# The MLP in units of 1024 hidden columns by one tile of 512 positions

### Which function is being tuned?

```python
def rmsnorm(x, g):
    return x * rsqrt(mean(x * x, axis=-1) + 1e-6) * g

def channel_mlp(h, w1, w2):            # w1 1024 x 4096, w2 4096 x 1024
    return square(relu(h @ w1)) @ w2

for i in range(4):
    x = x + mixer[i % 3](rmsnorm(x, norm_mix[i]))
    x = x + channel_mlp(rmsnorm(x, norm_mlp[i]), m_w1[i], m_w2[i])
return rmsnorm(x, norm_final)
```

### Which lines change?

The MLP now has 16 units of 1024 hidden columns (two slots of w1, two of w2) and one tile. A unit has 64 matmuls of w1 into eight banks, and its second product sums eight matmuls in one bank where it summed four, so VectorE adds to x 8 times for 64 matmuls and not for 32. `m_aT` is doubled in size. The four slots of a quarter are all released in the unit of the last tile. GpSimd's loads go w1, w1, w2, w2. The sums of squares for the MLP's norm are moved: in layers 0 and 3 that of tile 0 goes ahead of the mixer's last load of weights, and that of tile 1 behind the load of the MLP's first w1 slot; in layer 1 that of tile 1 goes behind two w1 loads. The statistics matmul of tile 1 comes later in mixer A, those of tiles 2 and 3 stand behind the second products of units 0 and 1.

```diff
-UNITS = [(2 * q + e, 2 * p + j) for q in range(4) for p in range(2) for e in range(2) for j in range(2)]
+UNITS = [(q, tt) for q in range(4) for tt in range(4)]
...
     def pe_w2(pe, l, i):
-        fb, tt = UNITS[i]
+
+        q, tt = UNITS[i]
         for dc in range(KC):
             bk = pe_take(pe, ("w2", l, i, dc))
-            pe.wait_ge(("w", "w2", l, fb))
-            pe.wait_ge(("aT", l, i, 3))
-            w = w_slot(("w2", l, fb), 4)
-            for fc in range(4):
-                mm = pe.e.matmul(bk[:], lhsT=w[:, fc, dc * 128:(dc + 1) * 128], rhs=m_aT[i % 2][:, fc, :],
-                                 start=(fc == 0), stop=(fc == 3))
-            keys = [("w2", l, i, dc)] + ([("w_used", ("w2", l, fb))] if tt == 3 and dc == 7 else [])
+            for fc in range(8):
+                use = ("w2", l, 2 * q + fc // 4)
+                pe.wait_ge(("w", *use))
+                pe.wait_ge(("aT", l, i, fc))
+                mm = pe.e.matmul(bk[:], lhsT=w_slot(use, 4)[:, fc % 4, dc * 128:(dc + 1) * 128], rhs=m_aT[i % 2][:, fc, :],
+                                 start=(fc == 0), stop=(fc == 7))
+            keys = [("w2", l, i, dc)] + ([("w_used", ("w2", l, 2 * q + h)) for h in range(2)] if tt == 3 and dc == 7 else [])
             mm.then_inc(*up("banks", *keys))
...
-        for i in range(32):
-            if first <= i + 1 < 32:
+        for i in range(16):
+            if first <= i + 1 < 16:
                 pe_w1(pe, l, i + 1)
-            if i in (2, 3):
-                pe_stat_sum(pe, ("m", l, i))
-            if i in (29, 30):
-                pe_stat_sum(pe, ("n", l + 1, i - 29) if l < 3 else ("f", 3, i - 29))
+            if i in (13, 15):
+                pe_stat_sum(pe, ("n", l + 1, (i - 13) // 2) if l < 3 else ("f", 3, (i - 13) // 2))
             pe_w2(pe, l, i)
+            if i in (0, 1):
+                pe_stat_sum(pe, ("m", l, i + 2))
...
     def dve_mlp(dve, l):
...
-            if i in (30, 31):
-                dve_after(dve, l, i - 30)
+            if i == 0:
+                dve_prep(dve, l, 3)
+            if i in (14, 15):
+                dve_after(dve, l, i - 14)
             for dc in range(KC):
-                dve_add(dve, ("w2", l, i, dc), dc, tt, xv(l, fb))
+                dve_add(dve, ("w2", l, i, dc), dc, tt, xv(l, q))
...
     def pool_mlp(pool, l):
-        for fb in range(8):
-            load(pool, ("w1", l, fb), dram["m_w1"][l, fb])
-            if fb == 1 and l == 2:
-                sum_squares(pool, ("m", l, 0))
-                sum_squares(pool, ("m", l, 1))
-            if fb == 2:
-                sum_squares(pool, ("m", l, 2))
-                sum_squares(pool, ("m", l, 3))
-            load(pool, ("w2", l, fb), dram["m_w2"][l, fb])
+        for q in range(4):
+            for h in range(2):
+                load(pool, ("w1", l, 2 * q + h), dram["m_w1"][l, 2 * q + h])
+                if (q, h) == (0, 0) and l % 3 == 0:
+                    sum_squares(pool, ("m", l, 1))
+                if (q, h) == (0, 1) and l == 1:
+                    sum_squares(pool, ("m", l, 1))
+                if (q, h) == (0, 1) and l == 2:
+                    sum_squares(pool, ("m", l, 0))
+                    sum_squares(pool, ("m", l, 1))
+                if (q, h) == (1, 0):
+                    sum_squares(pool, ("m", l, 2))
+                    sum_squares(pool, ("m", l, 3))
+            for h in range(2):
+                load(pool, ("w2", l, 2 * q + h), dram["m_w2"][l, 2 * q + h])
...
     def pool_mixer_a(pool, l):
...
-        sum_squares(pool, ("m", l, 0))
-        sum_squares(pool, ("m", l, 1))
+                    if (dp, h) == (3, 0) and tt == 3:
+                        sum_squares(pool, ("m", l, 0))
```

More of the change, by code:

```diff
@@ L184, with xv @@
 NT = 4
-UNITS = [(2 * q + e, 2 * p + j) for q in range(4) for p in range(2) for e in range(2) for j in range(2)]
+UNITS = [(q, tt) for q in range(4) for tt in range(4)]
 S = 512 * NT
 PHASES = ("a0", "m0", "b1", "m1", "c2", "m2", "a3", "m3")
-def xv(l, fb=None):
-    return 9 * l + (1 if fb is None else 2 + fb)
+def xv(l, q=None):
+    return 5 * l + (1 if q is None else 2 + q)
 def build_program():
@@ L251, in build_program @@
         m_rs01 = sb("m_rs01", (128, 2, 512), F32, ph)
-        m_aT = [sb(f"m_aT{i}", (128, 4, 512), BF16, ph) for i in range(2)]
+        m_aT0 = sb("m_aT0", (128, 8, 512), BF16, ph)
         m_rl = [sb(f"m_rl{i}", (128, 512), F32, ph) for i in range(2)]
@@ L255, in build_program @@
         m_rs23 = sb("m_rs23", (128, 2, 512), F32, ph)
+        m_aT = [m_aT0, sb("m_aT1", (128, 8, 512), BF16, ph)]
     m_rstd = [m_rs01[:, 0, :], m_rs01[:, 1, :], m_rs23[:, 0, :], m_rs23[:, 1, :]]
@@ L324, in before @@
             return ("x", 7, 3, xv(l))
-        return ("x", 7, 3, xv(l - 1, 7)) if l else None
+        return ("x", 7, 3, xv(l - 1, 3)) if l else None
     def pe_take(pe, use, among=None):
@@ L346, in pe_stat_sum, with pe_w1 @@
         pe.e.matmul(bk[:], lhsT=onesm[:], rhs=sqb[slot(sq_ring, (k, 7))][:], start=True, stop=True).then_inc(*up("stat_mm", ("sq_taken", k, 7), ("stat", k)))
-    def pe_w1(pe, l, i):
-        fb, tt = UNITS[i]
-        for fc in range(4):
+    def pe_w1(pe, l, i, lo=0, hi=8):
+        q, tt = UNITS[i]
+        for fc in range(lo, hi):
+            use = ("w1", l, 2 * q + fc // 4)
             bk = pe_take(pe, ("w1", l, i, fc))
-            pe.wait_ge(("w", "w1", l, fb))
+            pe.wait_ge(("w", *use))
@@ L353, in pe_w1 @@
             pe.wait_ge(("mh", l, tt, 7))
-            w = w_slot(("w1", l, fb), 8)
+            w = w_slot(use, 8)
             for kc in range(KC):
-                mm = pe.e.matmul(bk[:], lhsT=w[:, kc, fc * 128:(fc + 1) * 128], rhs=h_all[tt][:, kc, :],
+                mm = pe.e.matmul(bk[:], lhsT=w[:, kc, fc % 4 * 128:(fc % 4 + 1) * 128], rhs=h_all[tt][:, kc, :],
                                  start=(kc == 0), stop=(kc == 7))
-            keys = [("w1", l, i, fc)] + ([("w_used", ("w1", l, fb))] if tt == 3 and fc == 3 else [])
+            keys = [("w1", l, i, fc)] + ([("w_used", use)] if tt == 3 and fc % 4 == 3 else [])
@@ L372, in pe_w2 @@
             mm.then_inc(*up("banks", *keys))
     def pe_mlp(pe, l):
-        first = 2 if l == 2 else 0
+        first = 1 if l == 2 else 0
         if first == 0:
             pe_w1(pe, l, 0)
-        for i in range(32):
-            if first <= i + 1 < 32:
+        for i in range(16):
+            if first <= i + 1 < 16:
                 pe_w1(pe, l, i + 1)
-            if i in (2, 3):
-                pe_stat_sum(pe, ("m", l, i))
-            if i in (29, 30):
-                pe_stat_sum(pe, ("n", l + 1, i - 29) if l < 3 else ("f", 3, i - 29))
+            if i in (13, 15):
+                pe_stat_sum(pe, ("n", l + 1, (i - 13) // 2) if l < 3 else ("f", 3, (i - 13) // 2))
@@ L454, in o_part @@
                     pe_stat_sum(pe, ("n", l, tt + 2))
-                if tt == 3 and dc in (4, 6):
-                    pe_stat_sum(pe, ("m", l, dc // 2 - 2))
+                if tt == 3 and dc in (4, 7):
+                    pe_stat_sum(pe, ("m", l, dc // 7))
         if l == 0:
@@ L606, in pe_mixer_c @@
         back01(1)
-        pe_w1(pe, l, 0)
+        pe_w1(pe, l, 0, 0, 4)
         pe_stat_sum(pe, ("m", l, 0))
         back(2)
-        pe_w1(pe, l, 1)
+        pe_w1(pe, l, 0, 4, 8)
         pe_stat_sum(pe, ("m", l, 1))
@@ L652, in act_prep_inv, with act_w1 @@
         act_inv(act, ("m", l, tt), m_rstd[tt], mlp_free(l) if tt < 2 else ("cent", 3, 7) if l == 2 else None)
-    def act_w1(act, l, i):
-        for fc in range(4):
+    def act_w1(act, l, i, lo=0, hi=8):
+        for fc in range(lo, hi):
             act.wait_ge(("rl", l, i, fc))
-            act.wait_ge(("w2", l, i - 2, 7) if i > 1 else None)
+            act.wait_ge(("w2", l, i - 2, 7) if i > 1 else ("cent", 3, 7) if l == 2 and i == 1 else None)
             act.e.activation(out=m_aT[i % 2][:, fc, :], in_=m_rl[fc % 2][:], func=AF.Square).then_inc(*up("hidden", ("aT", l, i, fc)))
     def act_mlp(act, l):
-        first = 2 if l == 2 else 0
+        first = 1 if l == 2 else 0
         if first == 0:
             act_w1(act, l, 0)
-        for i in range(32):
-            if first <= i + 1 < 32:
+        for i in range(16):
+            if i == 0:
+                act_prep_squares(act, l, 2)
+            if first <= i + 1 < 16:
                 act_w1(act, l, i + 1)
[L667 to L674, removed]
+            if i == 0:
+                act_prep_squares(act, l, 3)
+            if i in (0, 1):
+                act_prep_inv(act, l, i + 2)
+            if i in (13, 15):
+                act_norm_inv(act, ("n", l + 1, (i - 13) // 2) if l < 3 else ("f", 3, (i - 13) // 2))
+            if i in (12, 13):
+                act_squares(act, ("n", l + 1, i - 12) if l < 3 else ("f", 3, i - 12), i - 12, xv(l, 3))
         if l < 3:
-            act_squares(act, ("n", l + 1, 2), 2, xv(l, 7))
+            act_squares(act, ("n", l + 1, 2), 2, xv(l, 3))
         else:
```

(52 more changed lines are left out.)

### Where does the old version spend its time?

One profiled execution on the slowest core, in us unless ns is written; L12 is line 12 of the kernel. 1 busy time (PEld: TensorE's weight loads), 2 busy tenths in 40 slices (PEclk: granted clock), 3 DMA queues, 4 the chain that ended last, 5 costly groups with the idle time before them and its releaser, 6 DMA issues.

```text
span 3374.5 us, 46098 instructions; the slowest of 8 cores (3359.1 to 3374.5 us)
## 1 busy us (share of the span) xinstructions
PE 3223.8 (96%) x15276; PEld 1507.4 (45%) x15581; DVE 2126.4 (63%) x3101; ACT 980.5 (29%) x1541; POOL 501.5 (15%) x548
## 2 busy tenths in 40 slices
PE   7999999999998899999898799999999999999998
PEld 3444444444443344444355344444444444444443
DVE  5856643656668766665666765556776575466656
ACT  3423322311133331112326531113422232321113
POOL 1121112200023320001222220002101211310001
PEclk8999999999999999999986999999999999999998
DMA  9987986212216632221214121222669879521112
GB/s 178 186 146 132 162 142 112 42 29 51 51 20 103 108 58 38 50 38 26 38 20 82 24 53 26 38 51 38 115 121 165 134 138 150 91 50 32 29 29 100
DMA packets 80052, 269.47 MB, mean 80 GB/s; under 512 B 4688, under 2 KB 6864, under 8 KB 79824
## 3 DMA queue, kind: packets, MB, share of 16 engines
q0 software_dynamic: 68704, 247.49, 42.8%
q1 hardware_dynamic: 11120, 19.01, 1.9%
HBM read 505.57 MB, written 8.39 MB: 152 GB/s over the span
## 4 chain that ended last, share of the span: by engine, by line
PE 89%; DVE 3%; DMA 3%; issue 2%; POOL 2%; ACT 1%; DVEq 0%; POOLq 0%; ACTq 0%; SPq 0%
PE bank L356 26%; PE bank L369 26%; PE bank L429 10%; PE bank L419 9%; PE bank L449 8%; PE bank L544 3%; POOL sqsum L1217 1%; PE bank L486 1%; PE bank L438 1%; DMA a_uT<-a_w_s 1%; DMA ring<-m_w 1%; PE bank L513 1%; PE bank L590 1%; DVE hTp L880 1%; PE bank L557 1%
## 5 line engine op out<-in xcount | busy, mean ns | idle before, releaser
L887 DVE TENSOR_TENSOR xT<-bank,xT 128x512 f32<-128x512 f32 x1152 | 782.5, 689 | 373.9 <-PE bank L449 204.0
L369 PE MATMUL bank<-m_aT,ring 128*128 128x512 bf16 x4016 | 899.5, 379 | 4.2
L658 ACT ACTIVATE m_aT<-m_rl 128x512 bf16<-128x512 f32 x512 | 321.7, 629 | 1326.0 <-DVE m_rl L920 1326.0
L920 DVE SCALAR_TENSOR_TENSOR m_rl<-bank,m_rs 128x512 f32<-128x512 f32 x512 | 353.1, 691 | 527.2 <-PE bank L356 513.3
L369 PEld LDWEIGHTS bank<-m_aT,ring 128*128 128x128 bf16 x4096 | 400.6, 98 | 483.6 <-issue 1.4
L356 PE MATMUL bank<-m_hT,ring 128*128 128x512 bf16 x2004 | 450.4, 380 | 10.4 <-DMA ring<-m_w 6.0
L356 PE MATMUL bank<-hTp,ring 128*128 128x512 bf16 x2007 | 450.0, 379 | 2.1
L429 PE MATMUL bank<-hTp,ring 128*128 128x512 bf16 x1494 | 353.8, 379 | 2.0
L419 PE MATMUL bank<-ring,hTp 128*128 128x512 bf16 x1504 | 341.0, 386 | 11.9 <-DMA ring<-a_w_in 7.3
L449 PE MATMUL bank<-a_uT,ring 128*128 128x512 bf16 x1504 | 336.6, 382 | 2.8 <-DMA ring<-a_w_out 1.0
L356 PEld LDWEIGHTS bank<-m_hT,ring 128*128 128x128 bf16 x2048 | 200.4, 98 | 251.9 <-issue 12.1
(11 more groups left out here) (117 smaller groups left out, 2096.1 us busy)
## 6 DMA issues: line engine op xcount, KB each, us to landing
ring<-a_w_in POOLq DMA_DIRECT2D x96, 1024.0 KB, 14.7
ring<-m_w POOLq DMA_DIRECT2D x64, 1024.0 KB, 8.3
ring<-a_w_out POOLq DMA_DIRECT2D x64, 768.0 KB, 8.4
ring<-b_w_in POOLq DMA_DIRECT2D x8, 1024.0 KB, 9.0
ring<-b_w_out POOLq DMA_DIRECT2D x8, 1024.0 KB, 10.2
out<-xT SPq DMA_DIRECT2D x16, 512.0 KB, 3.5
xT<-x SPq DMA_DIRECT2D x6, 1024.0 KB, 64.4
ring<-c_w_in POOLq DMA_DIRECT2D x4, 1024.0 KB, 8.6
```

The costliest lines, as they stand in the source:

```text
L369: mm = pe.e.matmul(bk[:], lhsT=w[:, fc, dc * 128:(dc + 1) * 128], rhs=m_aT[i % 2][:, fc, :], start=(fc == 0), stop=(fc == 3))
L658: act.e.activation(out=m_aT[i % 2][:, fc, :], in_=m_rl[fc % 2][:], func=AF.Square).then_inc(*up("hidden", ("aT", l, i, fc)))
L887: dve.e.tensor_tensor(out=xs(dc, tt), in0=bank(use)[:], in1=xs(dc, tt), op=ALU.add).then_inc(*up("x_sum", ("x", dc, tt, v), ("drained", use)))
L920: dve.e.scalar_tensor_tensor(out=m_rl[fc % 2][:], in0=bank(("w1", l, i, fc))[:], scalar=0.0, in1=m_rstd[tt], op0=ALU.max, op1=ALU.mult).th ...
```

### How long did it take before?

| what | before |
|---|---|
| time, median of 3 runs | 3375.24 us |
| profiled execution, its time | 3375.84 us |
| its span (slowest core) | 3374.5 us |
| TensorE busy | 3223.8 us (96%), 15276 matmuls in the trace |
| VectorE busy | 2126.4 us (63%) |
| ScalarE busy | 980.5 us (29%) |
| GpSimd busy | 501.5 us (15%) |
| granted TensorE clock, mean of the span | 0.969 |
| chain that ended last: w1 and w2 products (L356, L369) | 26% and 26% of the span |
| additions to x (L887) on VectorE | 1152, 782.5 us busy, 689 ns each |

### Faster or slower?

Faster: a run takes 1.7% less time than it did.

The kernel after takes 3316.7 to 3318.8 us, the kernel before 3373.4 to 3375.8 us: a ratio of 0.983, 95% interval 0.9815 to 0.9844, or 57 us less.

The account below looks back on a forecast made before the run. TensorE was taken to bound the MLP; 22.7 us at MLP ends, 3 at the kernel's end and 16 at MLP starts, together 42, gave 3333; with a few us of new waits and a little clock gain, 3335 us, range 3314 to 3358.

Parts of the forecast that it names:

- Half the additions are worth nothing in the MLP's middle: In the MLP's middle TensorE is busy 278.6 of 280 us, so halving VectorE's additions by itself gains nothing.
- The three waits at the ends of the MLPs go: At MLP ends, the next mixer's first product stops waiting for a bank, as VectorE catches up: 22.7 us.
- The waits in front of the MLPs: At MLP starts, waits for GpSimd's sums and for weights issued behind them go once the sums move: 16 us.
- New waits, a few us: Slots released late and together delay the next mixer's weights and third sum of squares: a few us lost.
- The rival: Late releases starve each next mixer and new quarter of weights, some 5 us at about a dozen places: near 3385; slower 0.04.
- a little back: At the seams the clock no longer falls, which gives back a little time; no figure given.

### Why was the prediction right, and where a term was too small?

**The main cause.** The kernel became 57 us faster because TensorE no longer waits where mixers and MLPs meet: three waits of 7.5 to 7.6 us for a bank that VectorE had not emptied, some 16 us of waits for GpSimd's sums and for weights issued behind them, about 3 us of the same backlog at the kernel's end, and the lower clock that followed most of these waits. About 42 us are the waits and about 15 the clock. With only VectorE's order changed at the end of three MLPs (the second normalised tile made behind the last eight additions and not ahead of them) the kernel before took 3342.4 to 3345.3 us; with only the sums moved, 3351.7 to 3355.2 us; with both, and the old units, 3320.6 and 3321.7 us, against 3316.7 to 3318.8 us for the whole change.

**Half the additions are worth nothing in the MLP's middle: right.** The prediction argued this from TensorE being busy for 278.6 of 280 us there before. With 448 additions put back into the new kernel, away from the ends of the MLPs, it took 3319.6 to 3324.7 us, and TensorE was busy for 280 of 280 us. Of the 3.6 us that its middle run lies above that of the change, 2.0 are a wait at the start of layer 2's MLP; where the rest is stays open.

**The three waits at the ends of the MLPs go, 22.7 us: right in size.** At the end of an MLP the next mixer's first product waited for a bank that VectorE had yet to add to x. The reason given for the gain, that second products twice as long leave VectorE time to catch up with the same work, holds in the new kernel: its last additions wait for TensorE. The work was not quite the same: the eight operations that make the second tile, ahead of these additions, took 5.39 us, and 9.86 before. But the first of the additions ended at about 1003.6 us and TensorE's product started at 1009.60, so by these times the longer products alone would have been enough (an estimate; no run shows it). And longer units are only one way. VectorE was late because it made a normalised tile, which nobody needed yet, ahead of eight additions that TensorE's banks hung on; making it behind them removes the same waits with the old units.

**The waits in front of the MLPs, 16 us: right.** Statistics matmuls waited there for GpSimd's sums, and first products for weights that GpSimd issued behind those sums; the prediction let both go. With the sums alone moved, these two kinds of wait fell from 24.6 to 8.4 us, by 16.2.

**New waits, a few us: right.** The slots of the weight ring now come free late and together, and the prediction allowed a few us for it. It shows as a wait of 1.75 us for the third tile's sum in mixer B. The rival, that weights would starve the next stage by some 5 us at about a dozen places, did not come about: in the new kernel the MLP's products wait for no weights at all, and the MLPs of layers 0, 1 and 3 run in 442.9 us each. (A dozen times 5 us on top of 3333 would have made 3393, not the 3385 given for the rival.)

**The term that was mis-sized is the clock, "a little back".** The prediction's sum held 42 us of waits, and of the clock only a little beside a few us of new waits, so it ended at 3335. All of TensorE's waits together fell by 42.7 us, 41.8 of them in the places of the sum; the profiled span fell by 58.0. The other 15 us are time in which TensorE worked, but slower. Before, the granted clock was 0.64 to 0.70 in the three waits of 7.5 to 7.6 us, and in the 30 us behind them its mean was 0.91, 0.92 and 0.85, a mix of the 1.2 and the 2.4 GHz level; after, it is 1.00. The missing shares are 9.6 us there; with VectorE's order alone changed, the span fell by 33.4 us and the waits by 24.9, which leaves 8.5. In front of the MLPs of layers 0 and 3 the mean was 0.91 and is 1.00, and with the sums alone moved the span fell by 24.2 us for 18.5 us of waits, which leaves 5.7. Behind a wait of 3.4 us in front of layer 1's MLP the clock had been 1.00 before, too. The Trainium skill, on its page "TensorE: Matmul & The Clock Gate" (section "What's actually happening"), says that the engine's default is the lower clock and that activity releases it; these rows agree, with 1.00 in each of these five stretches once its wait was gone. The rows that priced it, the granted clock in the stretches behind the seams, were in the trace before, and with these 15 us taken off as well the forecast would have been 3320.

### What carries over to other kernels?

On an engine that is not short of time on average, look at the seams, the places where one stage of the kernel meets the next: what stands in its queue ahead of the operation that frees another engine's buffer or issues its next load, and is it needed yet? Moving a piece of work that nobody waits for behind one that somebody does can give what a rebuilt tiling gives, and is a far smaller edit. When such a wait of TensorE goes, read the granted clock behind it too: with the order alone changed, three waits of 22.7 us in all went at the ends of the MLPs, and the span fell by 33.4 us.

### What did the runs show of the hardware?

VectorE's late additions before had a second cause that had not been expected. The eight operations that make a normalised tile (scalings) took 9.86 us for the second tile where those of the first took 5.38:

```profile
1007.87 5.38 DVE L880 SCALAR_TENSOR_TENSOR hTp<-xT,pv,rsd 128x512 bf16<-128x512 f32 x8
```

GpSimd was adding squares during the second. The groups of VectorE in that stretch before, and GpSimd's (count, busy us, mean ns):

```profile
L880 DVE SCALAR_TENSOR_TENSOR hTp<-xT,pv,rsd 128x512 bf16<-128x512 f32 x8 | 9.9, 1300 | 0.0
```

```profile
L1217 POOL TENSOR_TENSOR sqsum<-sqsum,rsq 128x512 f32<-128x512 f32 x5 | 7.1, 1427 | 0.7
```

The same scalings in the kernel after, with GpSimd idle, and those of the next tile there, which ran beside GpSimd's additions again:

```profile
L886 DVE SCALAR_TENSOR_TENSOR hTp<-xT,pv,rsd 128x512 bf16<-128x512 f32 x8 | 5.4, 747 | 1.1 <-ACT rsd L642 1.1
L886 DVE SCALAR_TENSOR_TENSOR hTp<-xT,pv,rsd 128x512 bf16<-128x512 f32 x8 | 9.9, 1306 | 13.4 <-PE bank L490 13.4
```

A scaling took 1300 and 1306 ns beside GpSimd's additions and 747 without. While both ran, the two engines went in step: in the timelines before, scalings start at 1020.17, 1021.74, 1023.30 and 1024.85 us, GpSimd's operations at 1019.85, 1021.41, 1022.97 and 1024.53, one for one. With VectorE's order alone changed in the kernel before, it was the additions from a bank that ran beside the same sum, and the 16 of them took 9.65 us, no more than elsewhere. So the shift of order also moved the scalings, both of whose large inputs lie in SBUF, largely out of GpSimd's way. The Trainium skill, on its page "SBUF — State Buffer" (section "SBUF: two separate sides"), says that VectorE instructions with two inputs in SBUF contend with GpSimd's reads of SBUF for a shared port; the trace agrees, with 1300 against 747 ns, but no run here took GpSimd's additions away alone, so the cause is argued and not shown. Of the 7.6 us wait the slow-down made up to 4.5 us (9.86 less 5.38).
